# Routing's logits, candidate tables and ranks placed in PSUM

**Profiler page.** How to read it: one execution, slowest core, us unless ns; L and a number is a source line. 1 busy time by engine, 2 the same in 40 slices (tenths; PEclk the granted TensorE clock), 3 DMA queues, 4 the chain that set the end, 5 groups by cost and what they waited for, 6 DMA issues and landing times.

```text
span 465.2 us, 8983 instructions
## 1 busy us (share of the span) xinstructions
PE 416.0 (89%) x3554; PEld 338.1 (73%) x3554; DVE 236.0 (51%) x529; ACT 191.1 (41%) x284; POOL 164.1 (35%) x109
## 2 busy tenths in 40 slices
PE   8999999999999899999979899997507999958983
PEld 7899999999999899999947466454203665534841
DVE  3589999999999935784384321211200122101014
ACT  4774556749985769444263112111100221201004
POOL 6689888882999983008040000000000000000001
PEclk9999999999999999999988899999956999978997
DMA  8886777752665378958894899999999999999982
GB/s 281 278 251 219 276 275 279 240 182 92 175 201 182 133 258 286 364 189 325 312 386 159 351 380 388 410 420 413 419 420 423 417 421 421 419 423 418 417 348 91
DMA packets 58159, 143.52 MB, mean 309 GB/s; under 512 B 4820, under 2 KB 43740, under 8 KB 46856
## 3 DMA queue, kind: packets, MB, share of 16 engines
q1 hardware_dynamic: 58104, 142.96, 81.4%
q10 hardware_dynamic: 16, 0.00, 0.0%
HBM read 141.91 MB, written 1.05 MB: 307 GB/s over the span
## 4 chain that ended last, share of the span: by engine, by line
PE 65%; DMA 13%; SPq 12%; DVE 5%; issue 3%; ACT 1%; POOLq 0%; DVEq 0%
PE ps L1398 14%; PE ps L1397 14%; PE ps L1399 14%; PE ps L1615 9%; DMA ring<-in_w_down 8%; PE ps L1662 5%; SPq L454 5%; SPq L450 4%; DMA ring<-in_w_gate 3%; SPq L472 3%; PE ps L1591 3%; DMA ring<-in_w_in 2%; PE ps L1566 2%; PE ps L1445 1%; SPq L489 1%
## 5 line engine op out<-in xcount | busy, mean ns | idle before, releaser
L614 POOL TENSOR_TENSOR ring_r<-ring,ring_r 128x1024 fp32r<-128x1024 f32 x58 | 146.8, 2567 | 57.6 <-ACT ring_r L667 57.6
L1397 PE MATMUL ps<-u_hi,ring_r 128*128 128x256 f32 x368 | 103.6, 282 | 2.4 <-issue 1.4
L1398 PE MATMUL ps<-u_lo,ring_r 128*128 128x256 f32 x368 | 104.1, 283 | 0.0
L1399 PE MATMUL ps<-u_hi,ring_r 128*128 128x256 f32 x368 | 104.0, 282 | 0.0
L995 DVE SCALAR_TENSOR_TENSOR ps<-cpad,par,ps 128x256 f32<-128x256 f32 x232 | 92.1, 484 | 1.1 <-ACT ps L694 1.1
L1615 PE MATMUL ps<-ring,xslot 128*32 128x256 f32 (+1 forms) x704 | 55.2, 412 | 26.6 <-DMA ring<-in_w_gate 18.0
L627 POOL TENSOR_TENSOR hres<-xslot,ring 128x512 f32<-128x512 f32 x1 | 1.3, 1267 | 219.7 <-ACT xslot L901 219.7
L667 ACT ACTIVATE ring_r<-ring 128x2048 fp32r<-128x2048 f32 x35 | 67.1, 1917 | 18.5 <-DMA ring<-in_w_rnn_out 9.5
L1397 PEld LDWEIGHTS ps<-u_hi,ring_r 128*128 128x128 f32 x368 | 69.9, 190 | 2.8 <-issue 2.7
L1399 PEld LDWEIGHTS ps<-u_hi,ring_r 128*128 128x128 f32 x368 | 69.1, 188 | 0.0
L1398 PEld LDWEIGHTS ps<-u_lo,ring_r 128*128 128x128 f32 x368 | 68.9, 187 | 0.0
(11 more groups left out here) (276 smaller groups left out, 758.3 us busy)
## 6 DMA issues: line engine op xcount, KB each, us to landing
ring<-in_w_up SPq DMA_DIRECT2D x28, 1024.0 KB, 14.3
ring<-in_w_in SPq DMA_DIRECT2D x24, 1024.0 KB, 5.6
ring<-in_w_gate SPq DMA_DIRECT2D x16, 1024.0 KB, 8.6
ring_high<-in_w_down SPq DMA_DIRECT2D x12, 1024.0 KB, 17.9
ring<-in_w_down SPq DMA_DIRECT2D x12, 1024.0 KB, 11.1
ring_high<-in_w_gate SPq DMA_DIRECT2D x8, 1024.0 KB, 14.4
extra<-in_w_gate SPq DMA_DIRECT2D x8, 1024.0 KB, 18.0
ring<-in_w_down SPq DMA_DIRECT2D x16, 512.0 KB, 17.3
```

Source lines behind the costliest of these rows:

```text
L614: gp.tensor_tensor(ring_r[:, MIX_SLOT + k % SEG, cols], ring[:, MIX_SLOT + k % SEG, cols], ring_r[:, HI_SLOT + k % SEG, cols].bitcast(F32) ...
L1397: pe.matmul(dst, w_hi(k), x_hi(k), start=(k == 0), stop=False)
L1398: pe.matmul(dst, w_hi(k), x_lo(k), start=False, stop=False)
L1399: last = pe.matmul(dst, w_lo(k), x_hi(k), start=False, stop=(k == KC - 1))
```

**Old kernel.**

| | before |
|---|---|
| median of 3 runs, us | 466.17 (465.51 to 469.49) |
| span of the profiled execution, us | 465.2 |
| TensorE products busy, us | 416.0 (89%) |
| VectorE busy, us | 236.0 (51%) |
| ScalarE busy, us | 191.1 (41%) |
| GpSimd busy, us | 164.1 (35%) |
| moved by DMA | 143.52 MB, mean 309 GB/s |

**Reference program.**

```python
def hierarchical_moe(u, ...):
    g_logits = t @ w_group_router + b_group_router            # 256 x 4
    g_val, g_idx = lax.top_k(jax.nn.softmax(g_logits), 1)
    e_logits = t @ w_expert_router + b_expert_router          # 256 x 32
    sel_logits = ...                                          # the 8 experts of the chosen group
    e_val, e_idx = lax.top_k(jax.nn.softmax(sel_logits), 2)
    weights = g_val * e_val / sum(e_val)
    for e in range(32):
        hid = silu(t @ w_gate[e]) * (t @ w_up[e])
        out = out + combine[:, e:e + 1] * (hid @ w_down[e])
```

**Patch.** The logits, the tables of first and second candidates and the ranks move from SBUF tiles (`logit`, `rt`) to PSUM banks 4 and 7. The group test for `chosen` reads the group table and its maximum instead of `drop`; the maximum of the kept logits is taken over `kept` instead of a smaller sum, which goes away; the subtraction that ScalarE's second exponent waits for stands behind the first selection instead of ahead of the ranks.

```diff
--- before.py
+++ after.py
@@ -380,6 +380,12 @@
         ranks_ps = ps[:, 5, 2 * NE:4 * NE]
         rankT_ps = ps[0:NE, 5, 4 * NE:4 * NE + T]
 
+
+
+        route_ps = ps[:, 4, :].rearrange("p (a t e) -> p a t e", a=8, t=TC)
+        logit_ps = ps[:, 7, T:T + TC * (NG + NE)].rearrange("p (t e) -> p t e", t=TC)
+        group_ps = ps[:, 7, T + TC * (NG + NE):T + TC * (NG + NE) + TC * NG].rearrange("p (t g) -> p t g", t=TC)
+
         def conv_acc(i, j):
             return ps[:, 6 + i % 2, j * T:(j + 1) * T]
 
@@ -1109,12 +1115,12 @@
 
             v.wait_ge(pe_logit, 1)
             for tc in range(TC):
-                last = step(v.scalar_tensor_tensor(out=logit[:, tc, :], in0=ps[:, 2 + tc, 0:NG + NE],
+                last = step(v.scalar_tensor_tensor(out=logit_ps[:, tc, :], in0=ps[:, 2 + tc, 0:NG + NE],
                                                    scalar=stat[:, 6 + tc:7 + tc], in1=brt[:, :],
                                                    op0=ALU.mult, op1=ALU.add))
             v.wait_ge(dve_step, last)
-            gl = logit[:, :, 0:NG]
-            el = logit[:, :, NG:]
+            gl = logit_ps[:, :, 0:NG]
+            el = logit_ps[:, :, NG:]
 
             def grouped(t):
                 return t.rearrange("p t (g e) -> p t g e", g=NG)
@@ -1122,9 +1128,10 @@
             def per_group(t):
                 return bcast(t.rearrange("p t (g a) -> p t g a", a=1), 3, PER_GROUP)
 
-            top_e, top_q, top_kept = (rt[:, 0, :, NG * a:NG * (a + 1)] for a in (2, 4, 6))
-            q_g, drop, chosen = rt[:, 3, :, 0:NG], rt[:, 2, :, 0:NG], rt[:, 3, :, 8:8 + NG]
-            is_top, q_e, first, kept, first_in, rest, second, q_2 = (rt[:, a, :, :] for a in (5, 6, 10, 4, 11, 7, 8, 6))
+            top_e, top_q = (rt[:, 0, :, NG * a:NG * (a + 1)] for a in (2, 4))
+            q_g, drop, chosen = group_ps, rt[:, 2, :, 0:NG], rt[:, 3, :, 8:8 + NG]
+            is_top, q_e, first, rest, rank_in, q_2 = (route_ps[:, a, :, :] for a in (0, 1, 2, 3, 4, 1))
+            kept, first_in, second = (rt[:, a, :, :] for a in (4, 11, 8))
             order_in = bcast(desc[:, 0:PER_GROUP].rearrange("p (t g e) -> p t g e", t=1, g=1), 1, TC)
             order_in = bcast(order_in, 2, NG)
 
@@ -1151,38 +1158,34 @@
             e = step(v.tensor_tensor(grouped(first), grouped(q_e), per_group(top_q), ALU.is_equal))
             v.wait_ge(dve_step, g)
             g = step(v.tensor_tensor(grouped(kept), grouped(el), per_group(drop), ALU.add))
-            side = step(v.tensor_scalar(chosen, drop, 0.0, None, ALU.is_equal))
+            side = step(v.tensor_tensor(chosen, q_g, bcast(col(14), 2, NG), ALU.is_equal))
             v.wait_ge(dve_step, g)
             e = step(v.scalar_tensor_tensor(out=rest, in0=first, scalar=-2e30, in1=kept, op0=ALU.mult, op1=ALU.add))
             v.wait_ge(dve_step, side)
             step(v.tensor_tensor(grouped(first_in), grouped(first), per_group(chosen), ALU.mult))
             v.wait_ge(dve_step, e)
             e = step(v.tensor_reduce(stat[:, 10:12], rest, AX, ALU.max))
-            side = step(v.tensor_tensor(top_kept, top_e, drop, ALU.add))
             v.wait_ge(dve_step, e)
             for tc in range(TC):
                 e = step(v.scalar_tensor_tensor(out=q_2[:, tc, :], in0=rest[:, tc, :], scalar=stat[:, 10 + tc:11 + tc],
                                                 in1=desc[:, :], op0=ALU.is_equal, op1=ALU.mult))
             v.wait_ge(dve_step, e)
             e = step(v.tensor_reduce(stat[:, 12:14], q_2, AX, ALU.max))
-            side = step(v.tensor_reduce(stat[:, 14:16], top_kept, AX, ALU.max))
+            side = step(v.tensor_reduce(stat[:, 14:16], kept, AX, ALU.max))
             v.wait_ge(dve_step, e)
             for tc in range(TC):
                 v.scalar_tensor_tensor(out=mask[:, tc, :], in0=q_2[:, tc, :], scalar=stat[:, 12 + tc:13 + tc],
                                        in1=first_in[:, tc, :], op0=ALU.is_equal, op1=ALU.add).then_inc(dve_mask, 1)
             for tc in range(TC):
                 step(v.tensor_scalar(second[:, tc, :], q_2[:, tc, :], stat[:, 12 + tc:13 + tc], None, ALU.is_equal))
-            v.wait_ge(dve_step, side)
-            v.tensor_tensor(stat[:, 8:10], stat[:, 10:12], stat[:, 14:16], ALU.subtract).then_inc(dve_route, 1)
-
 
             v.wait_ge(dve_mask, TC)
             v.wait_ge(pe_rank, 1)
             for tc in range(TC):
-                last = step(v.scalar_tensor_tensor(out=rt[:, 9, tc, :], in0=ps[:, 6, NE * tc:NE * (tc + 1)],
+                last = step(v.scalar_tensor_tensor(out=rank_in[:, tc, :], in0=ps[:, 6, NE * tc:NE * (tc + 1)],
                                                    scalar=1.0, in1=mask[:, tc, :], op0=ALU.add, op1=ALU.mult))
             v.wait_ge(dve_step, last)
-            v.scalar_tensor_tensor(out=rt[:, 11, :, :], in0=rt[:, 8, :, :], scalar=SECOND, in1=rt[:, 9, :, :],
+            v.scalar_tensor_tensor(out=rt[:, 11, :, :], in0=second, scalar=SECOND, in1=rank_in,
                                    op0=ALU.mult, op1=ALU.add).then_inc(dve_rank, 1)
 
             def fill_sel(u, ranks):
@@ -1194,7 +1197,9 @@
                         bcast(iota_s[:, 0:2 * P // n].rearrange("p (a s) -> p a s", a=1), 1, n), ALU.is_equal)
                 return ins
 
-            fill_sel(0, rt[:, 9, :, :]).then_inc(dve_sel, 1)
+            fill_sel(0, rank_in).then_inc(dve_sel, 1)
+            v.wait_ge(dve_step, side)
+            v.tensor_tensor(stat[:, 8:10], stat[:, 10:12], stat[:, 14:16], ALU.subtract).then_inc(dve_route, 1)
 
             counts = ps[:, 6, 2 * NE:3 * NE]
             link(v.scalar_tensor_tensor(out=place[:, 0, :], in0=counts[0:NE, :], scalar=float(NE), in1=desc[0:NE, :],
```

**Estimate beforehand.** VectorE's routing, waiting on GpSimd, was taken to hold up TensorE from 235.2 to 244.9 us. Selection 2.6 us earlier plus 0.6 from the gather made 3.2 us, giving 463.0 us, range 461.0 to 465.5.

**Outcome.** The edit saved 1.0% of the run time.

The changed kernel takes 461.94 us, the median of 10 runs (459.64 to 464.62), against 466.56 us of before (10 runs, 465.51 to 469.49): a ratio of 0.9897, 95% interval 0.9872 to 0.9922, so 4.6 us less (3.6 to 6.0). The profiled execution has a span of 459.0 us. From run to run both kernels vary by 4 to 5 us, so single spans say little; what follows is read from distances inside one trace, most of them counted from the start of the logits' operation on VectorE (235.24 us before, 234.81 after).

The account below looks back on a forecast made before the run.

Parts of the forecast that it names:

- The mechanism: VectorE's routing, 235.2 to 244.9 us: small operations reading several SBUF operands last a GpSimd operation; after the change none should wait.
- two terms: Selection at about 242.3, 2.6 us earlier, and 0.6 us counted for a faster gather; sum 3.2 us.
- a gain over 1%: Whole kernel: faster by over 1%, chance 0.13; within 1% had 0.83, slower by over 1% 0.04.
- three lines: VectorE routing: L1136 1.17 us, pairs of L1138 2.45 and L1148 1.03; together some 0.8 us instead of 4.65.
- The masks were foreseen: End of VectorE's masks in routing: ready near 239.3 us, before 243.15.
- The step that failed: TensorE, busy until about 240.5, only then forms ranks; selection at about 242.3, 2.6 us earlier.
- the bound: TensorE ahead of the ranks: residual and one filler keep it busy until about 240.5 us.
- The gather was given 0.6 us: Gather on TensorE: 5.59 us before, 4.01 for a later one at full clock; 0.6 of those 1.6 counted.
- The fear: Gather: ScalarE's exponent and table load now come behind the selection and may hold it; so only 0.6 us counted.
- the gain would reach the end: The 3.2 us should reach the end: next load waits for first gate products; TensorE, then loads, follow one another.

**Why the prediction was right, and which term was too small.**

The forecast was 463.0 us (461.0 to 465.5), 3.2 us less than before; it came to 461.94, 4.6 us less. The mechanism was right and two terms were too small, both in the same direction. The ratio of 0.9897 (0.9872 to 0.9922) lies on the border of 1%: a gain over 1% had been given a chance of only 0.13.

The main cause of the 4.6 us is that VectorE's routing operations no longer wait for GpSimd. With the tables left in SBUF and only GpSimd's four operations cut short (the gather's lower parts left out) the kernel took 461.89 us, with the whole change 461.94, with both together 462.75, before it 466.04 to 466.56. In all three the masks of chosen experts come 3.9 us behind the start of the logits' operation on VectorE, before 7.9. About 4.0 us are the waits themselves.

The prediction said that three lines, on four and eight elements (L1136, L1138, L1148; five operations), last a GpSimd operation because their operands lie in SBUF, and that they would cost about 0.8 us instead of 4.65. By the timeline they take 0.85 us instead of 4.88. The traces of this case show it so: 1.25 us for an eight-element operation with two SBUF operands (L1136) beside GpSimd's 1.26, 0.16 in the changed kernel, where one of them lies in PSUM, and 0.16 with both in SBUF and GpSimd's work cut. A tensor_scalar of eight elements from SBUF to SBUF took 1.11 us (L1156 with three lines relieved), though it reads one tile only, and a reduction of one SBUF tile (L1145) kept its 0.22; what sets these two apart no run shows. That L995, with one of its tiles in PSUM, keeps its length beside GpSimd holds in the trace of before: with GpSimd busy in 18.95 of the 18.96 us from 30.73 to 49.69 (L614, eight operations) it took 481 to 485 ns, and with GpSimd idle, from 106.5 to 114.7, 481 to 483.

The masks were foreseen 4.1 us behind the logits' start (at 239.3); they came at 3.9. The step that failed is the next one: TensorE would be busy with the residual and a filler until 240.5, so the selection would come only 2.6 us earlier (its own numbers, 240.5 and 1.7, make it 2.7). It came 4.0 us earlier: the gather that waits for it starts 5.62 us behind the logits' start, before 9.64. The residual's 5.37 us were read from one trace in which it ran at a granted clock of 0.51 (235.0 to 238.4); in the trace of the changed kernel, and in four of the five other variants that were run, it ran at 1.00 and took 3.68 us, so TensorE was free before the masks. That the bound exists is shown by the changed kernel with GpSimd's work cut: there the residual took 5.38 us at 0.50 and held the ranks back for 1.2 us.

The gather was given 0.6 us of the 1.6 between its lengths at a clock of 0.55 and at the full clock, for fear of ScalarE's exponent and table load behind the selection. It gained 1.0: 4.63 us instead of 5.59. The fear was right in kind: TensorE's weight loads waited 0.48 us for ScalarE, and with the order of before and GpSimd's work cut the gather took 4.08. Fillers in TensorE's idle stretch alone, with every wait of VectorE left in place, brought the gather to 4.07 us at full clock, so this part follows from TensorE's idle stretch and not from the tables. The median fell by 1.5 us with them, but the ratio (0.998, 0.9956 to 1.0004) does not exclude no change.

With these two terms the sum is 4.0 + 1.0 = 5.0 us at the first expert products, and the time moved by 4.6 (3.6 to 6.0); the forecast was 3.2. That the gain would reach the end was right: the next weight load still waits for the first gate products, and was issued 13.9 us behind the logits' start instead of 18.9.

Whether PSUM operands cost VectorE time of their own is answered: with GpSimd's work cut in both kernels, logits to masks takes 3.88 us with PSUM tables and 3.89 with SBUF tables, and an operation on 64 elements takes at most about 10 ns more (0.21 to 0.23 us, with SBUF tables 0.21 to 0.22). So is whether the new order made the gain: with the order alone the kernel took 467.38 us, 1.0008 of before (0.9968 to 1.0047), with VectorE's waits in place.

Why so many tables had to move was not in the prediction. With only the logits and the group table in PSUM the three long lines shrank to 0.84 us in sum, and four lines behind them grew to 0.80 to 1.28 us each; the masks came 0.7 us earlier and the time stayed (1.0002, 0.9968 to 1.0036).

**What to carry to other kernels.**

Where a VectorE operation on a few elements lasts as long as a GpSimd operation beside it (here 1.25 us beside 1.26, and 0.16 without the wait), suspect that it waits for GpSimd's operation to end, though the trace calls it busy and names no releaser; here one operand in PSUM instead of SBUF took the wait away. Relieve every operation of the stretch that GpSimd's work covers, not only those that are long, or the wait moves on, as it did here to four operations of 0.80 to 1.28 us; shortening GpSimd's work brought as much here (461.89 us, the change 461.94). And before a bound is taken from another engine's duration, look at the granted clock it ran at: the same eight products took 5.37 us at 0.51 in one execution and 3.68 at 1.00 in another.

**What the runs had not been expected to show.**

The residual, with the same products ahead of it in all kernels, ran at a granted clock of 0.51 and 0.50 in two of the seven traces (5.37 and 5.38 us) and at 1.00 in five (3.68 us); it did so once before the change and once with it, so it does not follow from the change, and its cause stays open. In the trace of the changed kernel TensorE also ran the first down products (16 of them) in 3.65 us, where before they took 5.35; but the kernel with SBUF tables and GpSimd's work cut has 5.35 there and the same time, so this is not counted as part of the gain.

An operation with two SBUF operands did not wait every time. With only the logits and the group table in PSUM, L1158, on 64 elements with two SBUF operands, took 0.21 us (239.35 to 239.56) where GpSimd went from its third operation to its fourth, behind a tensor_scalar that had waited 1.11 us, and the next one with two SBUF operands (L1160) took 1.28 us.
